# Output matrix multiplied in fp32 from the ring, its column halves on two partition halves of a bank

**Profile.** The page is one execution under the profiler, slowest core; times in us unless marked ns, Lnnn a source line. Parts: engine busy times, 40 slices in busy tenths (PEclk is TensorE's granted clock), DMA queues, the critical chain, the costliest instruction groups (busy, mean ns, idle before and its releaser), DMA issues.

```text
span 541.1 us, 6480 instructions; the slowest of 8 cores (534.2 to 541.1 us)
## 1 busy us (share of the span) xinstructions
PE 480.6 (89%) x2312; PEld 378.8 (70%) x2312; DVE 430.1 (79%) x620; ACT 271.0 (50%) x365; POOL 113.3 (21%) x56
## 2 busy tenths in 40 slices
PE   4737778999999948997999999999999999999993
PEld 1536567787777737785888876777888998678661
DVE  3879946978889995777798989869988897776494
ACT  3843323242333724555666365555646556755473
POOL 0036626967787700000000000000000000000001
PEclk9978879999999979998999999999989999999998
DMA  8999949979999789999999899988877989966841
GB/s 221 330 307 308 306 141 329 314 268 332 324 324 305 254 223 307 326 326 296 284 326 318 275 313 321 286 278 289 278 249 260 337 266 323 341 236 217 254 161 40
DMA packets 46842, 151.44 MB, mean 280 GB/s; under 512 B 5472, under 2 KB 6512, under 8 KB 46103
## 3 DMA queue, kind: packets, MB, share of 16 engines
q1 hardware_dynamic: 46745, 151.00, 86.4%
q0 software_dynamic: 32, 0.01, 0.0%
q10 hardware_dynamic: 32, 0.01, 0.0%
HBM read 150.46 MB, written 0.55 MB: 279 GB/s over the span
## 4 chain that ended last, share of the span: by engine, by line
PE 57%; DMA 16%; DVE 12%; POOL 6%; ACT 4%; issue 3%; SPq 1%; DVEq 0%; ACTq 0%
DMA w_raw<-stream 11%; PE bank L567 11%; PE bank L569 10%; PE bank L568 10%; PE bank L573 6%; PE bank L574 6%; DMA xo<-x_own 5%; DVE w_lo L1085 4%; POOL w_lo L1433 4%; DVE w_raw L1139 3%; ACT w_hi L903 2%; PE bank L623 2%; PE bank L626 2%; PE bank L629 2%; POOL h_lo L1438 2%
## 5 line engine op out<-in xcount | busy, mean ns | idle before, releaser
L903 ACT ACTIVATE w_hi<-w_raw 128x1024 fp32r<-128x1024 f32 (+7 forms) x209 | 187.1, 921 | 178.6 <-DMA w_raw<-stream 108.7
L1085 DVE TENSOR_TENSOR w_lo<-w_raw,w_hi 128x1024 fp32r<-128x1024 f32 (+3 forms) x176 | 184.7, 1077 | 40.0 <-ACT w_hi L903 39.1
L1433 POOL TENSOR_TENSOR w_lo<-w_raw,w_hi 128x896 fp32r<-128x896 f32 (+7 forms) x33 | 78.1, 2372 | 62.2 <-ACT w_hi L903 62.2
L567 PE MATMUL bank<-w_hi,h_hi 128*128 128x512 f32 (+1 forms) x192 | 71.4, 372 | 9.7 <-DVE w_lo L1085 9.6
L1448 POOL TENSOR_TENSOR fin<-fin,x_again 64x512 f32<-64x512 f32 x1 | 1.7, 1726 | 344.7 <-ACT fin L1070 344.7
L569 PE MATMUL bank<-w_hi,h_lo 128*128 128x512 f32 (+1 forms) x192 | 69.2, 360 | 0.0
L568 PE MATMUL bank<-w_lo,h_hi 128*128 128x512 f32 (+1 forms) x192 | 69.1, 360 | 0.0
L573 PE MATMUL bank<-w_hi,own 128*128 128x512 f32 (+2 forms) x144 | 56.4, 398 | 3.3 <-DVE w_lo L1085 3.3
L567 PE MATMUL bank<-h_hi,w_hi 128*128 128x512 f32 x112 | 45.5, 406 | 13.4 <-ACT xo_T L942 6.6
L574 PE MATMUL bank<-w_lo,own 128*128 128x512 f32 (+2 forms) x144 | 53.3, 377 | 0.0
L1139 DVE CUSTOM_DVE_ANT_0 w_raw<-w_raw,c_bc,b 128x1024 f32<-128x1024 f32 x16 | 31.1, 1941 | 22.8 <-DMA w_raw<-stream 22.8
(11 more groups left out here) (215 smaller groups left out, 791.1 us busy)
## 6 DMA issues: line engine op xcount, KB each, us to landing
w_raw<-stream SPq DMA_DIRECT2D x225, 512.0 KB, 7.6
w_raw<-stream SPq DMA_DIRECT2D x34, 256.0 KB, 6.9
w_raw<-stream SPq DMA_DIRECT2D x17, 448.0 KB, 6.1
x_sb<-x SPq DMA_DIRECT2D x4, 1024.0 KB, 12.1
w_raw<-stream SPq DMA_DIRECT2D x9, 320.0 KB, 6.5
w_raw<-stream SPq DMA_DIRECT2D x8, 274.0 KB, 5.5
w_raw<-stream SPq DMA_DIRECT2D x8, 262.0 KB, 6.0
bias_t<-t_rows SPq DMA_DIRECT2D x6, 128.0 KB, 6.5
```

Of the source, the lines that this page charges most:

```text
L567: pe.matmul(dst, a_hi, b_hi, start=first, stop=False)
L903: act.activation(split(w)[0], raw(w), ACT.Copy).then_inc(hi_done, 1)
L1085: dve.tensor_tensor(lo, raw(w), hi.bitcast(F32), ALU.subtract).then_inc(lo_done, 1)
L1433: pool.tensor_tensor(lo, raw(w), hi.bitcast(F32), ALU.subtract).then_inc(pool_lo, 1)
```

**Starting point.**

| | us |
|---|---|
| Median of 3 runs | 545.06 |
| Lowest, highest | 540.57, 546.34 |
| The profiled execution | 542.88 |
| Its span, slowest core | 541.1 |
| Spans of the 8 cores | 534.2 to 541.1 |
| TensorE busy | 480.6 (89%) |
| VectorE busy | 430.1 (79%) |
| ScalarE busy | 271.0 (50%) |
| GpSimd busy | 113.3 (21%) |

**Computes.**

```python
def _rms_norm(x, g):
    xf = x.astype(jnp.float32)
    y = xf * lax.rsqrt(jnp.mean(xf * xf, axis=-1, keepdims=True) + NORM_EPS)
    return (y * g.astype(jnp.float32)).astype(x.dtype)
...
        y = jnp.concatenate([y_a * jax.nn.silu(z_a),
                             y_f * jax.nn.silu(z_f),
                             y_n * jax.nn.silu(z_n)], axis=-1) @ w_out[l]
        x = x + gate[:, None] * _rms_norm(y, post_norm[l])
```

**Modification.** The 32 units of `w_out` are no longer split: TensorE reads them from `w_raw` in fp32, with the unrounded `yT` (64 columns) as the stationary operand. The two 512-column pieces of a unit go to partitions 0 to 63 and 64 to 127 of one bank, in place of two banks. `y_sum` and the copies before it go; the squares, the product with the gain and the last addition act on 128 partitions, and one small matmul of `stack` with the sums of squares joins the halves. The result is stored in four transfers from two queues.

```diff
+SPLIT_W = [w for w, u in enumerate(WEIGHTS) if LOADS[u][0] != "out"]
+S_OF = {w: s for s, w in enumerate(SPLIT_W)}
+DVE_W = [w for w in SPLIT_W if w not in POOL_W]
...
-    for n in range(2):
-        at(HALF_END + n, "y_rows", n)
-        at(HALF_END + 1 + n, "y_sum", n)
-        at(HALF_END + 2 + n, "y_square", n)
+    at(HALF_END, "y_square")
+    at(HALF_END + 2, "y_gain")
...
-        (y_rows, g_bc, x_again, fin, y_sq_out, y_sq, y_tot, y_rstd), _ = row(
-            [("y_rows", [P, D], F32), ("g_bc", [OWN, D], F32), ("x_again", [OWN, D], F32),
-             ("fin", [OWN, D], F32), ("y_sq_out", [OWN, S], F32),
-             ("y_sq", [OWN, 4], F32), ("y_tot", [OWN, 1], F32), ("y_rstd", [OWN, 1], F32)], base)
+        (g_bc, x_again, fin, y_sq_out, y_sq, y_rstd), _ = row(
+            [("g_bc", [P, 2, S], F32), ("x_again", [P, 2, S], F32), ("fin", [P, 2, S], F32), ("y_sq_out", [P, S], F32),
+             ("y_sq", [P, 2], F32), ("y_rstd", [P, 1], F32)], base)
 
...
-        (y2, prob_T, prob, conv_z, yv), o_s = row(
-            [("y2", [P, KT, 2 * OWN], F32R), ("prob_T", [P, 2 * S + P], F32), ("prob", [P, 2, S], F32),
-             ("conv_z", [P, CT, OWN], F32), ("yv", [P, CT, OWN], F32)], o_mid)
+        (yT, prob_T, prob, conv_z), o_s = row(
+            [("yT", [P, KT, OWN], F32), ("prob_T", [P, 2 * S + P], F32), ("prob", [P, 2, S], F32),
+             ("conv_z", [P, CT, OWN], F32)], o_mid)
...
+        def y_of(m):
+
+            return (y_ready, 1) if m < CT else (mix_read, mix_of(m) + 1)
...
                 if u == END_AFTER:
 
                     sp.wait_ge(unit_used, H_END + 1)
-                    sp.dma_start(x_again[:, :], x_own[0:OWN, :]).then_inc(end_in, 16)
+                    for n in range(2):
+                        src = x_own[0:OWN, :].rearrange("q (h n c) -> q h n c", h=2, n=2)[:, :, n, :]
+                        sp.dma_start(x_again[n * OWN:(n + 1) * OWN, :, :], src).then_inc(end_in, 16)
                     sp.wait_ge(gate_out, 16)
-                    sp.dma_start(g_bc[:, :], bass.AP(tensor=gate_dram.tensor, offset=0,
-                                                     ap=[[0, OWN], [1, D]])).then_inc(end_in, 16)
-
-
-            for n in range(4):
-                if n < 3:
-                    sp.wait_ge(fin_done, n + 1)
-                else:
-                    sp.wait_ge(fin_added, 1)
-                sp.dma_start(out[:, n * S:(n + 1) * S], fin[:, n * S:(n + 1) * S]).then_inc(stored, 16)
+                    for n in range(2):
+                        src = bass.AP(tensor=gate_dram.tensor, offset=n * S, ap=[[0, OWN], [2 * S, 2], [1, S]])
+                        sp.dma_start(g_bc[n * OWN:(n + 1) * OWN, :, :], src).then_inc(end_in, 16)
+
+
+            for h in range(2):
+                sp.wait_ge(fin_done, h + 1)
+                sp.dma_start(out[:, 2 * h * S:(2 * h + 1) * S], fin[0:OWN, h, :]).then_inc(stored, 16)
             sp.wait_ge(stored, 64)
...
-                hi, lo = split(w)
-                pe.wait_ge(*lo_of(w))
+                if kind != "out":
+                    hi, lo = split(w)
+                    pe.wait_ge(*lo_of(w))
...
-                    pe.wait_ge(y_ready, mixed_before(m))
+                    pe.wait_ge(raw_in[WEIGHTS[w] % NRAW], RAW_AT[WEIGHTS[w]])
+                    pe.wait_ge(*y_of(m))
                     if i == 0:
                         pe.wait_ge(panel_act, 2 * len(PANELS))
                         pe.wait_ge(panel_dve, 2 * len(PANELS))
                     for n in range(2):
-                        ws = slice(n * S, (n + 1) * S)
-                        mm = beside(bank[2 * half + n][:, :], y2[:, m, :], hi[:, ws], lo[:, ws], i == 0, i == KT - 1)
+                        mm = pe.matmul(bank[half][n * OWN:(n + 1) * OWN, :], yT[:, m, :], raw(w)[:, n * S:(n + 1) * S],
+                                       start=i == 0, stop=i == KT - 1)
                 mm.then_inc(unit_used, 1)
...
-            def y_sum(n):
-
-                if n == 0:
-                    pe.wait_ge(tile_done, HF - KF_EARLY)
-                    pe.wait_ge(mix_read, 2 * PAIRS)
-                    pe.wait_ge(nmx_done, NJ)
-                    pe.wait_ge(turned, len(TURN))
-                pe.wait_ge((y_act, y_dve)[n % 2], n // 2 + 1)
-                pe.matmul(bank[4 + n][0:OWN, :], stack[:, 0:OWN], y_rows[:, n * S:(n + 1) * S],
-                          start=True, stop=True).then_inc(y_mm, 1)
-
...
-            y_sum(2)
-            y_sum(3)
+
+            pe.wait_ge(turned, len(TURN))
+            for h in range(2):
+                pe.wait_ge(y_sqd, h + 1)
+                mm = pe.matmul(TURNED[:, 0:1], stack, y_sq[:, h:h + 1], start=h == 0, stop=h == 1)
+            mm.then_inc(y_mm, 1)
...
-            def y_rows_out(n):
-                act.wait_ge(unit_used, (HALF_END if n < 2 else NW - 1) + 1)
-                act.activation(y_rows[:, n * S:(n + 1) * S], bank[n][:, :], ACT.Copy).then_inc(y_act, 1)
-
-            def y_square(n):
-                act.wait_ge(y_mm, n + 1)
-                if n >= 1:
-                    act.wait_ge(y_sqd, n)
-                act.activation(y_sq_out[:, :], bank[4 + n][0:OWN, :], ACT.Square,
-                               accum_out=y_sq[:, n:n + 1]).then_inc(y_sqd, 1)
+            def y_square(h):
+
+                act.wait_ge(unit_used, (HALF_END if h == 0 else NW - 1) + 1)
+                if h == 1:
+                    act.wait_ge(y_sqd, 1)
+                act.activation(y_sq_out[:, :], bank[h][:, :], ACT.Square, accum_out=y_sq[:, h:h + 1]).then_inc(y_sqd, 1)
...
-                if w + AHEAD < NW:
+                if w + AHEAD in S_OF:
...
             act.preload_act_table(ACT.Sqrt)
-            y_rows_out(2)
-            y_square(2)
-            y_square(3)
-            act.wait_ge(y_summed, 1)
-            act.activation(y_rstd[:, :], y_tot[:, :], ACT.Sqrt, scale=1.0 / D, bias=eps_c[0:OWN, :]).then_inc(y_std, 1)
-
-            act.wait_ge(y_scale, 1)
-            act.activation(fin[:, 3 * S:], fin[:, 3 * S:], ACT.Identity, scale=y_rstd[:, :]).then_inc(fin_scaled, 1)
+            y_square(1)
+            act.wait_ge(y_mm, 1)
+            act.activation(y_rstd[:, :], TURNED[:, 0:1], ACT.Sqrt, scale=1.0 / D, bias=eps_c[:, :]).then_inc(y_std, 1)
+            for h in range(2):
+                act.wait_ge(fin_done, h + 1)
+                act.dma_start(out[:, (2 * h + 1) * S:(2 * h + 2) * S], fin[OWN:, h, :]).then_inc(stored, 16)
...
-            def mixed(m0, n):
-
-                y = yv[:, 0:n, :]
-                hi, lo = y2[:, m0:m0 + n, 0:OWN], y2[:, m0:m0 + n, OWN:]
-                fence(dve.tensor_copy(hi, y))
-                dve.tensor_tensor(lo, y, hi.bitcast(F32), ALU.subtract).then_inc(y_ready, 1)
-
...
+            def y_gain(h):
+
+                dve.wait_ge(y_sqd, h + 1)
+                dve.tensor_tensor(fin[:, h, :], bank[h][:, :], g_bc[:, h, :], ALU.mult).then_inc(y_gained, 1)
...
+                        dve.tensor_tensor(yT[:, 0:CT, :], conv_z[:, :, :], zs[:, 0:CT, :], ALU.mult).then_inc(y_ready, 1)
...
-                        dve.tensor_tensor(yv[:, 0:2, :], MIX[:, 0:2 * OWN].rearrange("p (m q) -> p m q", m=2),
+                        dve.tensor_tensor(yT[:, m0:m0 + 2, :], MIX[:, 0:2 * OWN].rearrange("p (m q) -> p m q", m=2),
                                           zs[:, m0:m0 + 2, :], ALU.mult).then_inc(mix_read, 1)
-                        dve.wait_ge(mix_read, i + 1)
-                        mixed(m0, 2)
-
-            y_rows_out(3)
-            dve.wait_ge(end_in, 32)
-            for n in range(4):
-
-                dve.wait_ge(y_sqd, n + 1)
-                if n == 3:
-                    dve.tensor_reduce(y_tot[:, :], y_sq[:, :], AX.X, ALU.add).then_inc(y_summed, 1)
-                ins = dve.tensor_tensor(fin[:, n * S:(n + 1) * S], bank[4 + n][0:OWN, :], g_bc[:, n * S:(n + 1) * S],
-                                        ALU.mult)
-            fence(ins)
+
+            y_gain(1)
             dve.wait_ge(y_std, 1)
             dve.reciprocal(y_rstd[:, :], y_rstd[:, :]).then_inc(y_scale, 1)
             dve.wait_ge(y_scale, 1)
-            for n in range(3):
-                cs = slice(n * S, (n + 1) * S)
-                dve.scalar_tensor_tensor(out=fin[:, cs], in0=fin[:, cs], scalar=y_rstd[:, :], in1=x_again[:, cs],
+            dve.wait_ge(y_gained, 2)
+            for h in range(2):
+                dve.scalar_tensor_tensor(out=fin[:, h, :], in0=fin[:, h, :], scalar=y_rstd[:, :], in1=x_again[:, h, :],
                                          op0=ALU.mult, op1=ALU.add).then_inc(fin_done, 1)
...
-            pool.wait_ge(fin_scaled, 1)
-            pool.wait_ge(end_in, 32)
-            pool.tensor_tensor(fin[:, 3 * S:], fin[:, 3 * S:], x_again[:, 3 * S:], ALU.add).then_inc(fin_added, 1)
```

More of the change, by code:

```diff
@@ L232 @@
 POOL_W = list(range(N_FIRST))
-DVE_W = [w for w in range(NW) if w not in POOL_W]
+SPLIT_W = [w for w, u in enumerate(WEIGHTS) if LOADS[u][0] != "out"]
+S_OF = {w: s for s, w in enumerate(SPLIT_W)}
```

(64 more changed lines are left out.)

**Predicted.** The prediction took TensorE as the bound until about 510 us and the splits after it. Its terms, 4 + 2 + 3 + 2 = 11 us, were counted as 9 for transfers, giving 536 us, range 530 to 560.

**After the run.** Change in run time: -1.5%.

| | us |
|---|---|
| Before, median beside these runs | 542.86 |
| After, median of 4 runs | 534.34 |
| Ratio | 0.9854 (95% interval 0.9806 to 0.9902) |
| After, the profiled execution | 537.91 |
| Its span, slowest core (core 4) | 535.6 |

A second set of 4 runs of the same kernel, beside other runs of the kernel before, gave 535.35 against 543.97 us, ratio 0.9842 (0.9774 to 0.9909). The gain is about 8.5 us by the medians; the interval of the ratio stands for 5.3 to 10.5 us.

What follows compares the result with a forecast made beforehand.

Steps and rivals of the forecast that it cites:

- sum of 11 us: Whole gain: 4 us splits backlog, 2 us early y_sum, 3 us behind the last matmul, 2 us from units; counted as 9.
- The two fp32 calls of a unit overlap: Output units on TensorE: two calls on different output halves run beside each other, a unit costs about 0.9 us; an assumption.
- the other case: Output units: calls run one after the other, 1.72 us each, 32 units add 24 us, 560 us; chance of slower 0.33.
- 32 units give back 2 us: Output units on TensorE: about 0.9 us each in place of 0.96 us, so 32 units save 2 us.
- 4 us for the backlog of splits: Tail after 510 us, where the splits bind: removing the w_hi and w_lo work of the output units saves 4 us.
- 2 us for the two early sums and 3 us behind the last matmul: Tail: two early y_sum off TensorE save 2 us; late stacked sums gone and a shorter fin chain save 3 us.
- Some of it held back by the transfers: End of the kernel: transfers, which move nothing after 520 us, hold back part of the 11 us, so 9 is counted.
- Almost all splits off the path before 510 us: Before 510 us TensorE is the bound, so almost all of the 32 removed w_hi and w_lo are off the path.

**Why the prediction was right, and where it wasn't.**

The change made the kernel 8.5 us faster (542.86 to 534.34 us). From the first output matmul to the end, the 8 cores became 7.9 us faster in the mean (86.8 to 78.9 us). The main cause is the norm. It now works on 128 partitions where the product leaves its sums, so the copies and the matmuls that brought two partition halves together are gone. With the old norm, its result operations and its stores put back into the changed kernel, that part took 84.9 us in place of 78.9, so the norm carries 6.0 us. With the splits' work in both kernels the norm still carries 5.5 us (86.6 against 81.1 us); these two kernels ran in one set, and their times say 4.0 us (542.11 against 538.10 us). Each of these differences has about 0.3 us in it by which the put-back norm starts later than the old one did. The removed splits carry 1.7 us (86.6 against 84.9, with the old norm) to 2.2 us (81.1 against 78.9, with the new one). The product itself carries 0.2 us: with little but the product changed, 542.11 us were measured beside 543.97 us, ratio 0.9983 (0.9949 to 1.0018). No run put back VectorE's rounding of `y` or the old stores alone.

The prediction was 536 us, faster, with the range 530 to 560 us; 534.34 us lies in it. Its sum of 11 us, from which it took 2 us off, came near because its terms were off in both directions, which was luck.

- **The two fp32 calls of a unit overlap.** The prediction took this as an assumption and gave the other case 560 us. It held. With both calls on partitions 0 to 63, the kernel took 562.8 us and a unit 1.74 us; on two halves the unit takes 0.88 us in a row of units. The Trainium skill, "TensorE: Matmul & The Clock Gate", Part 3, says that matmuls with few output rows on different partition strips run at the same time, 2.38 times as fast for three of 32 rows. The traces agree, with 1.97 times for two fp32 calls of 64 rows.
- **"32 units give back 2 us": this step failed.** The prediction priced a unit at 0.9 us in place of 0.96 us and put what the change does to the matmuls between the units at nothing. From start to start (core 0 before, core 4 after) the 17 units up to the last key score took 17.0 us before and 16.4 us after, and the work between them 35.3 us before and 36.6 us after. A key score took 1.92 us in place of 1.81 us, the 16 matmuls that mix the values of a pair of heads 1.82 us in place of 1.70 us, a panel of 24 matmuls behind a unit up to 5.70 us in place of 5.46 us. So that stretch became 0.7 us longer (52.27 to 53.01 us), not shorter. With little but the product changed, the part from the first output matmul to the end took 86.6 us in place of 86.8 us: the term of 2 us measured 0.2 us.
- **"4 us for the backlog of splits": mis-sized.** Putting the work back cost 2.2 us in the stretches (2.75 us by the medians of two kernels in one set), and 1.7 us beside the old norm. The prediction read VectorE's 5.67 us in the chain as time that TensorE lost, for the most part. TensorE was busy for 9.68 and 9.33 of 10 us in the two stretches from 510 to 530 us before the change, so by the windows it stood idle for about 1 us there. The chain put the loss too high, and the windows put it a little too low, as the modelled end of a matmul lies some 0.16 us behind the point where the next could start:

```profile
513.09 0.40 PE L574 MATMUL bank<-w_lo,y 128*128 128x512 f32 x1
513.73 0.50 PE L573 MATMUL bank<-w_hi,y 128*128 128x512 f32 x1 [0.24 <-DVE w_lo L1085]
...
525.99 0.39 PE L574 MATMUL bank<-w_lo,y 128*128 128x512 f32 x1
527.05 1.07 PE L857 MATMUL bank<-y_rows,cst 128*64 128x512 f32 x2 [0.67 <-DVE y_rows L1328]
```

The first of these stops is 0.40 us by the starts (0.64 us where 0.24 is usual) and 0.24 us by the windows, the second 0.82 and 0.67 us. In the second, TensorE waits for a copy of the norm that stands behind the splits in VectorE's list.

- **"2 us for the two early sums and 3 us behind the last matmul": right in mechanism, late part too small.** The early matmuls were worth 1.8 us (20.71 against 18.88 us with the old norm back), or 1.2 us with the splits kept. The part behind the last output matmul shrank by 3.9 us, from 10.9 to 7.0. Of the chain there, a copy of 0.61 us and sums of 1.95 us went, and one `fin` operation of 0.75 us, one small matmul of 0.40 us and the root of 0.27 us stand where a product of 0.61 us and a run of result operations of 0.74 and 1.67 us stood.
- **"Some of it held back by the transfers", 11 us counted as 9: not seen.** From the first output matmul on, no idle time of TensorE on any core after the change ends with a transfer. The 2 us taken off made up for terms that were too large.
- **"Almost all splits off the path before 510 us": right.** Putting their work back made the first stretch 0.09 us longer (53.01 to 53.10 us), although 17 of the 32 units stand in it.

**What to carry to other kernels.**

Before counting the removal of work from an engine, hold the chain of waits against the busy time of the engine that is fed: a piece of 5.67 us in the chain was worth 1.7 to 2.2 us, as its consumer had other work for most of it. Matmuls with 64 output rows can go in pairs to two partition halves, which halves the price of fp32 here, but the matmuls woven between them became slower by as much as the units gained; price both. What made the kernel faster was that the epilogue then ran on all 128 partitions with half the operations and without gathering. Where an untouched first part scatters by several microseconds, compare stretches between two fixed instructions on every core; on TensorE's side they were good to some hundredths of a microsecond, where medians of two sets of runs hid a cost of 2 us. Inside such a stretch, count from start to start where ends are modelled.

**What the runs showed of the hardware.**

In this kernel a change between matmuls with a 64-column stationary operand and fp32 matmuls with one of 128 columns costs TensorE about 0.11 us in each direction. Two pieces of the timeline after the change show it (core 4):

```profile
506.62 1.89 PE L836 MATMUL bank<-prob_T,vals 128*128 128x64 f32 x16
508.44 1.08 PE L729 MATMUL bank<-w_raw,yT 128*64 128x512 f32 x4
...
519.32 2.00 PE L836 MATMUL bank<-prob_T,vals 128*128 128x64 f32 x16
521.25 7.09 PE L729 MATMUL bank<-w_raw,yT 128*64 128x512 f32 x32
```

From start to start, the same 16 matmuls take 1.82 us where a panel of 128 columns stands before them, and 1.93 us where an output unit of 64 columns does. Before the change, with 128 columns on both sides, they took 1.70 us (core 0):

```profile
517.63 1.89 PE L835 MATMUL bank<-prob_T,vals 128*128 128x64 f32 x16
519.33 0.48 PE L573 MATMUL bank<-w_hi,y 128*128 128x512 f32 x1
```

The Trainium skill, "TensorEngine Tiling (Array Packing)", Key Properties, says that changing the tiling mode drains TensorE. The numbers fit that. No run here changes the number of columns alone: the output units are fp32 after the change and fp32r before it, and the panels are fp32r, so a part of the 0.11 us may be the type's.

A second cost, of 0.10 us, comes with a change from fp32 to rounded (fp32r) matmuls and not with the columns. The chain after the change shows it larger than it is:

```profile
500.11 1.01 PE bank L729 x4
501.12 0.43 PE bank L566
501.55 0.23 PE bank L567
```

```profile
501.05 0.50 PE L566 MATMUL bank<-h_hi,w_hi 128*128 128x512 f32 x1
501.38 0.39 PE L567 MATMUL bank<-h_lo,w_hi 128*128 128x512 f32 x1
```

The chain counts from end to end, and part of the 0.43 us is how the ends are modelled: that of the unit lies 0.07 us behind the next start (501.05), that of a panel's matmul 0.17 us (501.38). By the starts, the second panel matmul follows after 0.33 us in place of 0.23. The kernel before has the same distance, 0.34 us, behind fp32 matmuls of 128 columns, and 0.24 us behind rounded ones:

```profile
498.20 0.40 PE L574 MATMUL bank<-w_lo,y 128*128 128x512 f32 x1
498.43 0.40 PE L567 MATMUL bank<-h_hi,w_hi 128*128 128x512 f32 x1
498.67 0.39 PE L568 MATMUL bank<-h_lo,w_hi 128*128 128x512 f32 x1
...
514.77 0.60 PE L815 MATMUL bank<-cst,prob 128*128 128x128 f32 x4
515.45 0.50 PE L573 MATMUL bank<-w_hi,y 128*128 128x512 f32 x1
515.79 0.40 PE L574 MATMUL bank<-w_lo,y 128*128 128x512 f32 x1
```
